# Expert stage: where the first gate product is turned, the order of sums and splits on VectorE, and a barrier kept between the layers only

## The diff under test

Three things. On TensorE the first unit of step 1, `up(1, 0)`, now runs ahead of `turn_g(0)`, with two waits that the order needs. On VectorE the second block's sum and gate product come ahead of the split `lo13(2)` in every step, and in an item's last step the first sum comes ahead of `lo13(0)`. The meeting of the engines and the clearing of semaphores happen only after the first layer.

```diff
 # TensorE, up(c, q, w, split), in the part for two-block items
                               if q == 2 and not (isinstance(c, int) and c == 0):
                                   pe.wait_ge(gT_lo_done, g0 + c)
+                              if q == 0 and isinstance(c, int) and c == 1:
+                                  pe.wait_ge(gu_ready[0], g0 + 1)
...
                           pe.wait_ge(f_lo, split)
+                          if q == 0 and isinstance(c, int) and c == 1:
+                              pe.wait_ge(silu_out[0], g0 + 1)
...
                           up(0, q, WIDTH[0], done + FIRST_13[q])
+                      up(1, 0, WIDTH[1], done + PER_STEP + 1)
                       turn_g(0, WIDTH[0])
-                      ups(1, WIDTH[1])
+                      for q in range(1, 4):
+                          up(1, q, WIDTH[1], done + PER_STEP + q + 1)
 # VectorE
-                      def step(c, w, w_next, before):
-                          lo13(0, before + 1, w_next)
+                      def step(c, w, w_next, before, last_step=False):
+                          if not last_step:
+                              lo13(0, before + 1, w_next)
                           with dve.If(tokens > P):
                               dve.wait_ge(part_out, (g0 + c) * 2 + 1)
                               tt(e_part[:, 0:w], bank[4][0:HD, 0:w], e_part[:, 0:w], ALU.add).then_inc(part_sum, 1)
+                          if last_step:
+                              lo13(0, before + 1, w_next)
                           lo13(1, before + 2, w_next)
...
                           tt(e_gate[:, 0, 0:w], e_silu[:, 0, 0:w], bank[4][:, 0:w], ALU.mult).then_inc(gu_ready[0], 1)
-                          lo13(2, before + 3, w_next)
                           with dve.If(tokens > P):
...
                                  ).then_inc(gu_ready[1], 1)
+                          lo13(2, before + 3, w_next)
...
-                      step(c, w, WIDTH[0], before)
+                      step(c, w, WIDTH[0], before, True)
 # SyncE at the end of a layer (GpSimd, TensorE, ScalarE, VectorE alike)
-            sp.wait_ge(layer_done, (layer + 1) * 3)
-            sp.wait_ge(rows_sent, layer + 1)
...
-            sp.sem_clear(range(mix_sems[0].num, mix_sems[-1].num + 1))
-            sp.sem_inc(layer_go, 1)
+            with sp.If(layer < 1):
+                sp.wait_ge(layer_done, 3)
+                sp.wait_ge(rows_sent, 1)
...
+                sp.sem_clear(range(mix_sems[0].num, mix_sems[-1].num + 1))
+                sp.sem_inc(layer_go, 1)
 # GpSimd
-            nc.gpsimd.iota(first_slots[:, 0:NT, 0], [[0, NT]], base=BIG_ID, channel_multiplier=0)
...
-            pool.wait_ge(layer_go, layer + 1)
+            with pool.If(layer < 1):
+                nc.gpsimd.iota(first_slots[:, 0:NT, 0], [[0, NT]], base=BIG_ID, channel_multiplier=0)
...
+                pool.wait_ge(layer_go, 1)
```

More of the change, by code:

```diff
@@ L610, in _ @@
                   sp.nop()
-            sp.wait_ge(layer_done, (layer + 1) * 3)
-            sp.wait_ge(rows_sent, layer + 1)
-            sp.sem_inc(clearing, 1)
-            if depth == 2:
-                with sp.If(layer < 1):
-                    load_w0(1)
[L617 to L621, removed]
-                    load_g0(1)
-                    sp.nop()
-            sp.sem_inc(clearing, 1)
-            sp.sem_clear(range(mix_sems[0].num, mix_sems[-1].num + 1))
-            sp.sem_inc(layer_go, 1)
+            with sp.If(layer < 1):
+                sp.wait_ge(layer_done, 3)
+                sp.wait_ge(rows_sent, 1)
+                sp.sem_inc(clearing, 1)
+                if depth == 2:
+                    load_w0(1)
+                sp.wait_ge(pool_done, 1)
+                sp.sem_inc(clearing, 1)
+                if depth == 2:
+                    load_g0(1)
+                sp.sem_inc(clearing, 1)
+                sp.sem_clear(range(mix_sems[0].num, mix_sems[-1].num + 1))
+                sp.sem_inc(layer_go, 1)
+                sp.nop()
+            sp.nop()
     @block.gpsimd
@@ L861, in _ @@
                   pool.nop()
-            nc.gpsimd.iota(first_slots[:, 0:NT, 0], [[0, NT]], base=BIG_ID, channel_multiplier=0)
-            link(nc.gpsimd.memset(first_slots[:, 0:NT, 1].bitcast(F32), 0.0))
-            pool.sem_inc(pool_done, 1)
-            pool.wait_ge(layer_go, layer + 1)
+            with pool.If(layer < 1):
+                nc.gpsimd.iota(first_slots[:, 0:NT, 0], [[0, NT]], base=BIG_ID, channel_multiplier=0)
+                link(nc.gpsimd.memset(first_slots[:, 0:NT, 1].bitcast(F32), 0.0))
+                pool.sem_inc(pool_done, 1)
+                pool.wait_ge(layer_go, 1)
+                pool.nop()
             pool.nop()
@@ L1367, in _ @@
                   pe.nop()
-            pe.sem_inc(layer_done, 1)
-            pe.wait_ge(layer_go, layer + 1)
+            with pe.If(layer < 1):
+                pe.sem_inc(layer_done, 1)
+                pe.wait_ge(layer_go, 1)
+                pe.nop()
             pe.nop()
@@ L1764, in _ @@
                   act.nop()
-            act.sem_inc(layer_done, 1)
-            act.wait_ge(layer_go, layer + 1)
+            with act.If(layer < 1):
+                act.sem_inc(layer_done, 1)
+                act.wait_ge(layer_go, 1)
+                act.nop()
             act.nop()
@@ L2375, in _ @@
                   dve.nop()
-            dve.sem_inc(layer_done, 1)
-            dve.wait_ge(layer_go, layer + 1)
+            with dve.If(layer < 1):
+                dve.sem_inc(layer_done, 1)
+                dve.wait_ge(layer_go, 1)
+                dve.nop()
             dve.nop()
```

## The program it belongs to

```python
for layer in range(DEPTH):                       # DEPTH = 2
    h = rms_norm(x, attn_norm[layer])
    ...                                          # three mixers, output projection
    x = x + jnp.concatenate([o_nsa, o_ssd, o_fox], axis=-1) @ w_out[layer]
    h = rms_norm(x, ffn_norm[layer])
    if layer % 2 == 0:
        x = x + swiglu(h, ffn_w1[idx], ffn_w3[idx], ffn_w2[idx])
    else:
        x = x + moe_ffn(h, moe_router[idx], moe_w1[idx], moe_w3[idx], moe_w2[idx])

def swiglu(h, w1, w3, w2):
    return (jax.nn.silu(h @ w1) * (h @ w3)) @ w2   # 1024 -> 2816 -> 1024
```

## The kernel as it stood

| what | value |
|---|---|
| median of 3 runs | 2326.89 us (2324.38 to 2330.26) |
| profiled execution, its own time | 2321.57 us |
| its span in the profile | 2319.9 us |
| TensorE busy | 2079.4 us, 90% of the span |
| VectorE busy | 1330.2 us, 57% |
| ScalarE busy | 1098.4 us, 47% |
| share of TensorE in the chain that ended last | 79% |
| expert stage: first and last matmul start | 1204.1 and 2297.8 us |
| one-block item, 1484 to 1600 us | TensorE busy 110.8 of 116.0 us, DMA 335 GB/s |
| two-block item, 1313 to 1484 us | TensorE busy 164.5 of 171.0 us, DMA 208 GB/s |

### One profiled run, no edit

One profiled execution on the slowest core, in us unless ns is written; L12 is line 12 of the kernel. 1 busy time (PEld: TensorE's weight loads), 2 busy tenths in 40 slices (PEclk: granted clock), 3 DMA queues, 4 the chain that ended last, 5 costly groups with the idle time before them and its releaser, 6 DMA issues.

```text
span 2319.9 us, 30677 instructions
## 1 busy us (share of the span) xinstructions
PE 2079.4 (90%) x10818; PEld 1740.2 (75%) x10819; DVE 1330.2 (57%) x1448; ACT 1098.4 (47%) x1244; POOL 221.2 (10%) x213
## 2 busy tenths in 40 slices
PE   6988996999999399788929999999999999999995
PEld 5975885888888289577918778787878778787784
DVE  4545544444554353565249665688866487655654
ACT  3442424344343332544227654577755476545543
POOL 2122001000100102300022000001010010000000
PEclk9998997999999699898959999999999999999998
DMA  8120037655753730201249875599975499754752
GB/s 189 56 64 1 1 101 264 224 173 163 236 172 118 126 112 29 64 1 55 92 140 391 309 238 189 191 390 341 384 260 190 173 330 336 265 191 159 269 182 63
DMA packets 237561, 419.52 MB, mean 181 GB/s; under 512 B 31060, under 2 KB 117152, under 8 KB 237472
## 3 DMA queue, kind: packets, MB, share of 16 engines
q1 hardware_dynamic: 231264, 405.73, 51.9%
q0 software_dynamic: 6208, 12.64, 2.3%
HBM read 407.49 MB, written 16.87 MB: 183 GB/s over the span
## 4 chain that ended last, share of the span: by engine, by line
PE 79%; DVE 7%; issue 5%; ACT 4%; DMA 3%; POOL 1%; POOLq 0%; ACTq 0%; DVEq 0%; SPq 0%
PE bank L876 19%; PE bank L878 19%; PE bank L877 19%; PE bank L1272 4%; PE bank L1273 3%; PE bank L1057 2%; PE bank L1294 2%; PE bank L1295 2%; DVE b_e_w_lo L2272 1%; DMA b_e_w<-in_moe_w_dram 1%; PE bank L980 1%; PE bank L1308 1%; PE bank L1048 1%; PE bank L1021 1%; PE bank L1039 1%
## 5 line engine op out<-in xcount | busy, mean ns | idle before, releaser
L2272 DVE TENSOR_TENSOR b_e_w_lo<-b_e_w,b_e_w_hi 128x2048 fp32r<-128x2048 f32 (+1 forms) x196 | 412.5, 2113 | 114.0 <-ACT b_e_w_hi L1668 113.2
L1668 ACT ACTIVATE b_e_w_hi<-b_e_w 128x2048 fp32r<-128x2048 f32 (+1 forms) x196 | 346.5, 1773 | 145.8 <-PE bank L878 84.9
L876 PE MATMUL bank<-b_e_w_hi,b_e_xT 128*128 128x512 f32 (+1 forms) x768 | 292.8, 381 | 9.1 <-DVE b_e_part L2306 7.9
L877 PE MATMUL bank<-b_e_w_lo,b_e_xT 128*128 128x512 f32 (+1 forms) x768 | 288.1, 375 | 0.0
L878 PE MATMUL bank<-b_e_w_hi,b_e_xT 128*128 128x512 f32 (+1 forms) x768 | 288.0, 375 | 0.0
L2278 DVE TENSOR_TENSOR b_e_w_lo<-b_e_w,b_e_w_hi 128x2048 fp32r<-128x2048 f32 (+1 forms) x96 | 202.4, 2108 | 46.6 <-ACT b_e_w_hi L1674 46.6
L1674 ACT ACTIVATE b_e_w_hi<-b_e_w 128x2048 fp32r<-128x2048 f32 (+1 forms) x96 | 170.3, 1774 | 80.3 <-PE bank L878 63.2
L876 PE MATMUL bank<-b_w_hi,b_hT_hi 128*128 128x256 f32 (+2 forms) x576 | 180.9, 314 | 2.8 <-DVE b_hT_lo L1795 2.8
L877 PE MATMUL bank<-b_w_lo,b_hT_hi 128*128 128x256 f32 (+2 forms) x576 | 181.1, 314 | 0.0
L878 PE MATMUL bank<-b_w_hi,b_hT_lo 128*128 128x256 f32 (+2 forms) x576 | 180.3, 313 | 0.0
L876 PEld LDWEIGHTS bank<-b_e_w_hi,b_e_xT 128*128 128x128 f32 x768 | 146.4, 191 | 41.5 <-DVE b_e_w_lo L2272 8.7
(11 more groups left out here) (393 smaller groups left out, 4011.8 us busy)
## 6 DMA issues: line engine op xcount, KB each, us to landing
b_e_w<-in_moe_w_dram SPq DMA_DIRECT2D x244, 1024.0 KB, 7.2
b_f_w<-in_ffn_w_dram SPq DMA_DIRECT2D x92, 512.0 KB, 4.9
b_e_w<-in_moe_w_dram SPq DMA_DIRECT2D x48, 512.0 KB, 3.8
b_f_w<-in_ffn_w_dram SPq DMA_DIRECT2D x23, 1024.0 KB, 4.8
b_w_raw<-in_w_in_dram SPq DMA_DIRECT2D x6, 1552.0 KB, 6.6
b_wo_raw<-in_w_out_dram SPq DMA_DIRECT2D x8, 1024.0 KB, 7.7
b_w_raw<-in_w_in_dram SPq DMA_DIRECT2D x4, 1560.0 KB, 9.0
b_w_raw<-in_w_in_dram SPq DMA_DIRECT2D x4, 1536.0 KB, 15.0
```

Of the source, the lines that this page charges most:

```text
L876: mm(dst, ah, bh, start=start, stop=False)
L877: mm(dst, ah, bl, start=False, stop=False)
L1668: fn(e_w13_hi[:, q, :, 0:w], e_w13[:, q, :, 0:w], ACT.Copy).then_inc(f_hi, 1)
L2272: tt(e_w13_lo[:, q, :, 0:w], e_w13[:, q, :, 0:w], e_w13_hi[:, q, :, 0:w].bitcast(F32), ALU.subtract).then_inc(f_lo, 1)
```

## Measured

Change in run time: -0.67%.

The changed kernel takes 2307.91 us, the median of seven runs (2304.26 to 2314.94), beside 2324.38 us (2320.34 to 2330.26) for the kernel before in seven runs. The ratio is 0.9933, with a 95% interval of 0.9915 to 0.9952: some 16 us, less than half of the 37 us forecast.

The account below looks back on a forecast made before the run. TensorE was taken to bound the expert stage. Gains of 14.6 + 6.8 + 11.3 + 7.2 + 1.5 = 41.4 us, less about 4.5 for new waits, left 37 us: 2290 us, between 2279 and 2305.

Parts of the forecast that it names:

- first turns of the two-block items: Four waits of 4.5 us for the second gate product shrink to 0.8 (14.6 us), and slow matmuls behind return 6.8 us.
- first turns of the one-block items: Of 8.2 us of waits, a unit of 12 matmuls covers 7.3 us; about 4 us of slow matmuls also return.
- sum in the last step: The sum waits behind a split of 2.2 us; put ahead, 1.8 of each 2.0 us go, 7.2 us together.
- end: The last clearing and meeting, which follow the memset, took about 1.3 us between layers; counted as 1.5 us.
- taken off for waits that appear behind: About 4.5 us off: in one-block items TensorE may reach step 0's down weights, late from memory, too early.
- The strongest way to slower: `lo13(2)` 1.4 us later in 24 two-block steps delays loads; 33.6 us lost, about 2334 us; slower given 0.03.

## Afterwards

### Why the prediction was wrong

The forecast was 2290 us, 37 us faster; measured were 2307.91 us, some 16 us faster, outside the range of 2279 to 2305. The direction was right. The expert stage works through eight items, each the tokens of one expert, and four of them have a second block of tokens. An item is counted from the first transpose of its inputs on TensorE to that of the next; its first turn is `turn_g(0)`, where TensorE transposes the gate product of the first step. The forecast added up what each wait and the slow matmuls behind it cost (us):

| term | forecast | by the traces |
|---|---|---|
| first turns of the two-block items, waits 14.6 and slow matmuls 6.8 | 21.4 | 6.9 |
| first turns of the one-block items | 11.3 | 2.1 |
| sum in the last step | 7.2 | 6.8 |
| end | 1.5 | 0.9 |
| taken off for waits that appear behind | -4.5 | within the rows above |
| together | 36.9 | 16.7 |

The stretches of 116.0 and 171.0 us that the forecast took for a one-block and a two-block item reach beyond one item (the third is 103.4 us long and the second 168.7), but no term hangs on them.

**The main cause.** The long waits at the first turns of the two-block items went as forecast: 4.5 us became 0.87, and the matmuls behind 0.87 us were not slow. But TensorE then came to unit 2 of the next step about 5 us earlier than before, counted from its last matmul of step 0: the 3.7 us of wait and 1.4 us of slow matmuls that it no longer lost. There it found the second block's sum of that step, which VectorE makes from two half results, behind a weight split of 2.28 us on VectorE, although the sum's input was ready. It waited 2.1 us, and the granted clock fell to 0.57 over the 4 us behind the wait, another 1.6 us: 15 us in the four items. That this is the cause was shown by taking that sum ahead of the split in every step but the first: the wait and the slow stretch went in all four items, these took 648.6 us in place of 663.8, and the kernel took 2293.23 us. The first turns then gave some 22 us, as forecast; what is still short of the forecast lies in the one-block items.

**The step that failed** is the sum itself: it took the gain at the turn as the gain in time, and followed TensorE only to the turn. The 4.5 us taken off for later waits named the down weights of step 0 in one-block items, and not the next product that TensorE needs in a two-block item; the runs showed 15 us there in its place. In the kernel before, TensorE waited 2.0 us in each last step for a sum that stood behind a split. The change mended that pattern in the last step alone. The other term that failed is the 11.3 us of the one-block items, of which the weight stream let 2.1 through, as told below.

**The parts do not add up.** Two parts of the change act on the same wait of 4.5 us: TensorE's new order, and the split that VectorE now does behind the second gate product. With the last step's order in place and neither of the two, the two-block items took 671.7 us; with TensorE's order alone 663.8, with the split moved alone 658.9, and with both 663.8, from one profiled execution each. The moved split brings the second gate product earlier and cuts the wait by itself from 4.5 to 2.35 us; TensorE's order on top of it leads into the wait for the sum. The times say the same as far as they can: the kernel took 2305.96 us with TensorE's order put back and 2307.91 as changed, which their spread does not tell apart. With the sum first, TensorE's order is worth 9.7 us in these items (648.6 against 658.4).

**One-block items.** Here 11.3 us were expected: 7.3 of waits and 4 of slow matmuls. 2.1 us came, nearly all in the first item, and some 0.8 us of that are matmuls at the item's start that ran slow for longer before, ahead of anything that the change touches. In the two items that follow a two-block item, the first turn's wait fell from 2.9 to 0.2 us, and it came back as waits on the turned product and the next gate product, of 1.1 and 1.7 us in one and 0.7 and 1.8 in the other. The forecast had seen that the weights came late there, and took it for a correction to the sum; it is the limit of the stretch, and it was so before the change: ScalarE waited 15.7 us for the weights in one such item then and 15.8 now, and the stream ran at 394 to 397 GB/s in both kernels. With half the bytes of w1 and w3 loaded, the first of those waits went and the second fell to 0.9 us, and the four one-block items took 397.2 us: 8.7 us less than as changed, and 10.8 less than before the change, beside the 11.3 forecast. So it is the stream that takes back nearly all of that term, by one run. What is left of the second wait is work on VectorE, which has no gap ahead of that product.

**The last step.** 7.2 us were expected from the sum ahead of the split; by the trace 6.8 came, the waits of 1.98 us having fallen to 0.27 in each of four items. On the kernel before, this part alone gave a ratio of 0.9966 (0.9950 to 0.9982), about 8 us.

**The end.** 1.5 us were expected from the meeting of the engines that went, and the traces show 0.9.

**The strongest way to slower.** This was the split that comes 1.4 us later in the two-block steps. It cost nothing: with that split alone put back ahead of the products the kernel took 2308.43 us, beside 2307.91.

### What to carry to other kernels

A wait that is removed moves the engine forward in time to the next product it needs, so follow it past the wait until it stands at something it would have waited for anyway; here that was two units further. When a ready short operation stands behind a long one on an engine that works in order, look for the same pair in every step, and not only where the profile shows it being waited for now. Two changes that cure one wait did not add up here: time each alone beside both. And before a wait is counted as gain, see whether the engines that feed the waiting one wait for memory over the whole stretch; in the one-block items that was to be seen in the trace of the kernel before.

### What the runs showed of the hardware

Whether TensorE's clock fell behind a wait did not follow from the wait's length alone. In the changed kernel with TensorE's order put back, the first turn of all four two-block items waited 2.35 us, and the granted clock of the 4 us behind it (the third number from the end of each row) was 1.00 in two of them and 0.61 and 0.67 in the others:

```profile
1336.00:1340.00 4.00, 3.77 (x20) 3.09 (x21) 4.00 (x3) 3.98 (x5) 0.00 (x0) 1.00 0.39 105
1702.60:1706.60 4.00, 3.80 (x14) 3.03 (x15) 4.00 (x3) 3.98 (x5) 0.00 (x0) 0.61 0.51 154
1971.70:1975.70 4.00, 3.84 (x15) 3.02 (x16) 4.00 (x3) 3.98 (x5) 0.00 (x0) 0.67 0.40 108
2137.40:2141.40 4.00, 3.86 (x21) 3.14 (x22) 4.00 (x2) 3.98 (x5) 0.00 (x0) 1.00 1.04 395
```

In the changed kernel the four waits of 2.1 us all had slow matmuls behind them, about 1.6 us each; in the kernel before, the four waits of 1.98 us in the last steps had none: the granted clock over the 4 us behind each of them was 1.00. Here a wait of some 2 us cost nothing more or up to 1.6 us again.
